# Loading each 1 MB weight buffer as two half transfers, in a hybrid encoder block on eight cores

## What was changed

Each slot is loaded by two transfers, of columns 0 to 1023 and 1024 to 2047, with a semaphore each (eight instead of four). A transfer into a buffer that held a weight slot waits for VectorE's `w_lo` of the same half only; into a buffer that held a slot of `w_ada` for the whole step, as before. ScalarE waits for its own half. VectorE waits for both halves of a slot of `w_ada`, or for one half in the last section. In memory a slot keeps its layout, 8 KB per partition, so a transfer takes 4 KB of each partition's 8 KB row.

```diff
-    raw_full = sems("raw_full", 4)
+    raw_full = sems("raw_full", 8)
...
-            if n >= 4:
-                before, j = PLAN[n - 4]
-                if before == "w":
-                    sp.wait_ge(lo_done, 2 * j + 2)
-                else:
-                    sp.wait_ge(ada_step, j + 1)
...
-            sp.dma_start(raw[n % 4][:, :], src).then_inc(raw_full[n % 4], 16)
+            for half in range(2):
+
+                if n >= 4:
+                    before, j = PLAN[n - 4]
+                    if before == "w":
+                        sp.wait_ge(lo_done, 2 * j + half + 1)
+                    elif half == 0:
+                        sp.wait_ge(ada_step, j + 1)
+                at = slice(half * PIECE, (half + 1) * PIECE)
+                sp.dma_start(raw[n % 4][:, at], src[:, at]).then_inc(raw_full[2 * (n % 4) + half], 16)
...
-            if half == 0:
-                act.wait_ge(raw_full[pos % 4], landed(pos))
+            act.wait_ge(raw_full[2 * (pos % 4) + half], landed(pos))
...
-            dve.wait_ge(raw_full[pos % 4], landed(pos))
+            for half in range(2):
+                dve.wait_ge(raw_full[2 * (pos % 4) + half], landed(pos))
...
-            dve.wait_ge(raw_full[pos % 4], landed(pos))
+            dve.wait_ge(raw_full[2 * (pos % 4) + t], landed(pos))
```

## The program it belongs to

```python
def hybrid_layer(x, c, w_ada, b_ada, norm1_w, w_in, ...):
    mod = jnp.dot(jax.nn.silu(c), w_ada) + b_ada          # 2048 x 12288
    shift1, scale1, gate1, shift2, scale2, gate2 = jnp.split(mod[:, None, :], 6, axis=-1)
    h = rms_norm(x, norm1_w) * (1.0 + scale1) + shift1
    proj = jnp.dot(h, w_in)
    qkv_dn, z_dn, beta_dn, a_dn, q_sw, kv_sw, gates = split_last(proj, IN_SIZES)
    y_dn = deltanet_branch(qkv_dn, z_dn, beta_dn, a_dn, conv_w, dn_a_log, dn_dt_bias, dn_out_norm_w)
    y_sw = window_gqa_branch(q_sw, kv_sw, q_norm_w, k_norm_w, sink)
    gate_dn, gate_sw = jnp.split(jax.nn.sigmoid(gates), 2, axis=-1)
    merged = gate_dn * jnp.dot(y_dn, w_dn_proj) + gate_sw * jnp.dot(y_sw, w_swa_proj)
    x = x + gate1 * jnp.dot(merged, w_out)
    h = rms_norm(x, norm2_w) * (1.0 + scale2) + shift2
    u = jnp.square(jax.nn.relu(jnp.dot(h, w_mlp_in)))     # 2048 x 8192
    return x + gate2 * jnp.dot(u, w_mlp_out)              # 8192 x 2048
```

## The kernel as it stood

| what | value |
|---|---|
| measured time, median of 3 runs | 1345.73 us (1342.4 to 1347.42) |
| span of the profiled execution, slowest core | 1335.6 us |
| spans of the eight cores in it | 1320.4 to 1335.6 us |
| busy: TensorE, weight load, VectorE, ScalarE, GpSimd | 85%, 73%, 77%, 48%, 6% |
| share of the DMA queue that SyncE feeds | 68.8% of 16 engines' span, 306.59 MB |
| share of GpSimd's DMA queue | 4.7%, 19.17 MB |
| chain that ended last | PE 37%, DVE 26%, DMA 24%, ACT 8% |

### Its profile

One profiled execution on the slowest core, in us unless ns is written; L12 is line 12 of the kernel. 1 busy time (PEld: TensorE's weight loads), 2 busy tenths in 40 slices (PEclk: granted clock), 3 DMA queues, 4 the chain that ended last, 5 costly groups with the idle time before them and its releaser, 6 DMA issues.

```text
span 1335.6 us, 16766 instructions; the slowest of 8 cores (1320.4 to 1335.6 us)
## 1 busy us (share of the span) xinstructions
PE 1133.4 (85%) x6686; PEld 970.2 (73%) x6686; DVE 1028.8 (77%) x1270; ACT 643.1 (48%) x905; POOL 77.8 (6%) x120
## 2 busy tenths in 40 slices
PE   0522999999999977988988989989986999999995
PEld 0322789999999956977877878868775777777774
DVE  3578658899987958677777877868877888888883
ACT  0401755544443456125144134147666776767662
POOL 0000000132211111000000000000000000000000
PEclk9955999998998997999999999999998999999997
DMA  9999486999999799144143242159995999999992
GB/s 292 338 316 339 150 278 214 278 301 311 303 302 289 251 295 304 33 158 162 70 154 128 95 175 76 66 190 313 333 314 190 314 345 336 337 337 338 338 339 84
DMA packets 47325, 326.83 MB, mean 245 GB/s; under 512 B 5632, under 2 KB 5632, under 8 KB 9744
## 3 DMA queue, kind: packets, MB, share of 16 engines
q1 hardware_dynamic: 42192, 306.59, 68.8%
q0 software_dynamic: 5056, 19.17, 4.7%
HBM read 320.50 MB, written 5.24 MB: 244 GB/s over the span
## 4 chain that ended last, share of the span: by engine, by line
PE 37%; DVE 26%; DMA 24%; ACT 8%; issue 4%; SPq 0%; POOL 0%; DVEq 0%; ACTq 0%; POOLq 0%
DMA raw<-in_wstream_dram 14%; DVE w_lo L860 11%; PE bank L1291 8%; PE bank L1292 8%; PE bank L1293 8%; DVE ada_acc L838 6%; DMA raw<-in_adastream_dram 5%; ACT w_hi L476 5%; DMA raw<-in_mostream_dram 5%; PE bank L1572 3%; PE bank L1576 2%; PE bank L1322 2%; PE bank L1566 1%; DVE conv L994 1%; DVE ada_acc L852 1%
## 5 line engine op out<-in xcount | busy, mean ns | idle before, releaser
L476 ACT ACTIVATE w_hi<-raw 128x1024 fp32r<-128x1024 f32 x408 | 412.8, 1053 | 371.0 <-DMA raw<-in_wstream_dram 262.5
L860 DVE TENSOR_TENSOR w_lo<-raw,w_hi 128x1024 fp32r<-128x1024 f32 x408 | 485.5, 1228 | 120.5 <-ACT w_hi L476 119.0
L1291 PE MATMUL bank<-w_hi,h_hi 128*128 128x512 f32 x416 | 180.4, 434 | 32.4 <-DVE w_lo L860 23.2
L838 DVE SCALAR_TENSOR_TENSOR ada_acc<-raw,csilu,ada_acc 128x2048 f32<-128x2048 f32 x75 | 176.1, 2348 | 31.7 <-DMA raw<-in_adastream_dram 29.5
L1291 PE MATMUL bank<-act_hi,w_hi 128*128 128x264 f32 (+1 forms) x640 | 186.5, 291 | 1.8 <-DVE w_lo L860 1.8
L1293 PE MATMUL bank<-act_lo,w_hi 128*128 128x264 f32 (+1 forms) x640 | 182.8, 286 | 0.0
L1292 PE MATMUL bank<-act_hi,w_lo 128*128 128x264 f32 (+1 forms) x640 | 182.6, 285 | 0.0
L1292 PE MATMUL bank<-w_hi,h_lo 128*128 128x512 f32 x416 | 169.1, 407 | 0.0
L1293 PE MATMUL bank<-w_lo,h_hi 128*128 128x512 f32 x416 | 168.9, 406 | 0.0
L1291 PEld LDWEIGHTS bank<-w_hi,h_hi 128*128 128x128 f32 x416 | 81.3, 195 | 67.2 <-DVE w_lo L860 31.5
L1291 PEld LDWEIGHTS bank<-act_hi,w_hi 128*128 128x128 f32 x640 | 123.9, 194 | 3.0 <-issue 1.9
(11 more groups left out here) (292 smaller groups left out, 1722.1 us busy)
## 6 DMA issues: line engine op xcount, KB each, us to landing
raw<-in_wstream_dram SPq DMA_DIRECT2D x172, 1024.0 KB, 8.5
raw<-in_adastream_dram SPq DMA_DIRECT2D x80, 1024.0 KB, 9.4
raw<-in_mostream_dram SPq DMA_DIRECT2D x32, 1024.0 KB, 8.7
raw<-in_adalast_dram SPq DMA_DIRECT2D x8, 1024.0 KB, 4.9
xs<-in_xT_dram POOLq DMA_DIRECT2D x1, 4224.0 KB, 44.7
dn_d<-conv POOLq DMA_DIRECT2D x16, 256.0 KB, 7.4
dm_raw<-in_unit_masks_dram POOLq DMA_DIRECT2D x1, 2560.0 KB, 17.2
k_in<-dn_d POOLq DMA_DIRECT2D x8, 256.0 KB, 4.8
```

What stands on the lines that cost most here:

```text
L476: act.activation(w_hi[q % 4][:, :], raw[pos % 4][:, half * PIECE:(half + 1) * PIECE], ACT.Copy).then_inc(hi_done, 1)
L838: dve.scalar_tensor_tensor(out=acc[:, :], in0=src[:, :], scalar=csilu[:, m:m + 1], in1=acc[:, :], op0=ALU.mult, op1=ALU.add).then_inc(ada_ ...
L860: dve.tensor_tensor(w_lo[q % 4][:, :], raw[POS_W[w] % 4][:, half * PIECE:(half + 1) * PIECE], w_hi[q % 4][:, :].bitcast(FP32), ALU.subtrac ...
L1291: pe.matmul(out, a_hi, b_hi, start=first, stop=False)
```

## Expected

The prediction took full DMA engines to bound about 565 us, and TensorE or the chain through VectorE the rest. Short rows cost 11 us, earlier handover saves 4: 7 us slower, 1353 us, range 1337 to 1380.

## Timing with the edit

The edit cost 2.0% of the run time.

The changed kernel takes 1371.16 us (median of 4 runs, 1366.47 to 1377.35) beside 1344.07 us (4 runs, 1342.36 to 1347.42) for the kernel before. The ratio is 1.0198 with a 95% interval of 1.0164 to 1.0233, so it is about 2% slower, 27 us. The forecast was 1353 us, in a range of 1337 to 1380.

What follows compares the result with a forecast made beforehand.

Steps and rivals of the forecast that it cites:

- Where the kernel is bound: Full DMA engines bound about 565 us, at up to 339 GB/s; elsewhere TensorE or the chain through VectorE sets the pace.
- the 565 us: 20-100, 100-135, 250-345, 345-400, 900-1000 and 1100-1300 us, with DMA engines 94 to 100% busy.
- The gain of the finer handover: From 400 to 560 and 1000 to 1100 us and the last loads, earlier requests and starts save perhaps 4 us.
- The cost of the short rows: Full stretches: 8 to 34 ns extra per small piece, 2 to 8% per 4 KB row; 2% taken, 11 us.
- The step that failed: Over the whole kernel: 11 us for short rows minus 4 us for the earlier handover, 7 us slower.
- the input load: Up to 46 us, its rows of 2.1 KB share the queue: 311 to 336 GB/s with it, 339 without.

## Looking back

### Why the prediction was right in its direction and too small in its size

**The main cause.** The kernel became 27 us slower (1344.07 to 1371.16 us) mainly because of where in memory each half transfer reads: it takes 4 KB out of every 8 KB. With the halves of each slot packed in memory and nothing else different, still 584 transfers of 4 KB rows with the early handover (each half's load issued as soon as VectorE is done with that half), the kernel took 1347.23 us, 1.0013 times the kernel before. So 25 of the 27 us belong to the pitch, the distance of 8 KB from one row of a transfer to the next.

**Where the kernel is bound: right for the start and the MLP.** The forecast said that nothing the engines compute changes, and that a lower rate costs time in all of the 565 us in which the DMA engines are 94 to 100% busy. The first holds: TensorE has 1135 us of work in the trace after and 1133 before. The second holds for the start and the MLP only. From 1200 to 1300 us the DMA engines are as full as before (0.99 busy) and deliver 322 GB/s instead of 339. The first weight load is issued at 126.7 us instead of 116.4 on core 4, and the MLP's loads take 284.2 instead of 271.5 us. Between these two lie the other 250 of the 565 us, and there the time was 912.7 us instead of 912.3 on average over the eight cores, since a loss and a gain cancel: with both halves of a buffer handed over together, and nothing else different, it was 924.4 us. From 250 to 400 us the rate hardly changed (300 and 303 GB/s on core 4 where it was 306 and 294), with TensorE 95 to 100% busy in both kernels.

**The gain of the finer handover: right in kind, sized a little low.** The forecast credited 4 us for requests that start and land earlier. With the same half transfers but both issued only when both halves were used, and ScalarE and VectorE waiting for both, the kernel took 1380.44 us, ratio 1.0252 instead of 1.0198, so the early handover is worth about 0.5%, 7 us, a difference that the two intervals do not quite separate. In the traces the gain lies mostly between the first weight load and the MLP (912.7 instead of 924.4 us, mean of the cores). With packed halves it cancels most of what the short rows cost: 1.0066 for one transfer per slot, handed over whole, and 1.0013 for two with the early handover. These two intervals do not overlap (1.0038 to 1.0093 and 0.9999 to 1.0026), but that pair also differs in the number of transfers.

**The cost of the short rows: near the number, by two errors that cancel.** The forecast put an added cost of 8 to 34 ns on a small piece, called that 2 to 8%, and took 2% of 565 us, 11 us. But 8 ns is 2% of the 388 ns of an 8 KB piece; of a 4 KB row's share, 194 ns, it is 4%. One transfer per slot of 4 KB rows, with the waits of the kernel before, gave 328 GB/s instead of 339 in the full stretch: 16 engines x 4096 B / 328 GB/s is 200 ns a piece, against half of the 8 KB piece's 387 ns, so 6 ns or 3% more. By that measured 3% the forecast's sum would have been 17 us. The kernel was 0.66% slower, 9 us. In its trace, averaged over the eight cores, the first weight load comes 2.3 us later, the MLP's loads take 8.0 us longer (3% of 269.0), and all that lies between, with 250 of the 565 us, adds only 1.7 us. So the percentage was too low and the stretch too long, and the agreement of 11 with 9 us is luck.

**The step that failed: the sum stopped at the length of the row.** The forecast priced a 4 KB row as one that costs the same wherever it lies, and netted 11 us against 4 to get 7. The net of these two terms was in fact about 2 us, and the term that it left out, the pitch between the rows of one transfer, was 25 us. The forecast looked for evidence in the input load, whose rows of 2.1 KB lie side by side in memory, and so could not show this. The range of 1337 to 1380 us held the result only because its upper part allowed for a cost of 8% per short row, which isn't what happened.

**What the pitch does, and what stays open.** Four pitches of the same 4 KB rows were measured. The rate of core 4 in slices of 2.5 us, from 1100 to 1200 us, swings between 218 and 418 GB/s at a pitch of 8 KB; packed (4 KB) it stays within 269 to 362, at 12 KB (the halves of neighbouring slots interleaved in memory) within 302 to 364, and at 16 KB it swings again, 213 to 405. Of the eight cores' 320 slices 80, 20, 6 and 48 are under 290 GB/s, in that order. The times follow: 2% slower at 8 KB, nothing measurable packed (1.0013) or at 12 KB (one execution, 1339.38 us beside a median of 1338.17), 1.2% slower at 16 KB. So it is not that rows fail to touch, since at 12 KB none do. In the two kernels that swing, all rows of a transfer lie an even number of 4 KB blocks apart. That they load one part of the memory at a time would explain the swings, but no run shows it. Such crowding would also have to be worse at 16 KB than at 8 KB; 1380 us or more was expected there, and 1350.89 to 1357.56 us was measured. Why stays open.

The two cores of a pair also part company a little. Over 240 us of the MLP, with the rates of 1 us slices averaged over three, cores 0 and 1, 2 and 3, 4 and 5, 6 and 7 correlate with 0.31, 0.55, 0.52 and 0.57 when packed and with 0.63, 0.76, 0.48 and 0.63 at 12 KB (there four combinations across the pairs give -0.20 to 0.25); in the kernel before it is 0.26, 0.16, 0.37 and 0.24 (over 225 us, until core 7's loads end). In the changed kernel it is -0.06, -0.28, -0.37 and -0.25, at 16 KB -0.12, -0.06, -0.04 and -0.04. So neighbours that rise and fall together elsewhere do so no longer in the kernels that swing, and at 8 KB one core tends weakly to be fast while its neighbour is slow. The Trainium skill (HBM Reference, Specifications (TRN2)) says that the two cores of a pair share one memory domain and its bandwidth. A core above 400 GB/s beside a slow neighbour fits that, but the traces do not name a memory channel.

The Trainium skill (DMA: Bandwidth & Descriptors, Latency and other measured facts) reports copies within the memory whose rate falls as the row pitch grows over large powers of two, 207 GB/s at 512 KiB, 164 at 2 MiB and 103 at 4 MiB, and is 214 with 4 KiB added to the 4 MiB; it calls aliasing of memory channels an inference. Here the same sign shows at 8 and 16 KB, far below those pitches, and a pitch of 12 KB is free of it.

**Uneven cores.** Part of the 25 us comes through the slowest core. In the profiled executions the cores of the changed kernel end between 1345.3 and 1366.9 us, and those with packed halves between 1337.1 and 1343.6 us. Over four executions of the changed kernel the slowest core ends 11.8 us after the mean of the eight, over seven of the packed one 4.4 us; the means themselves are 1358.0 and 1340.8 us. So about 17 of the 25 us are in the mean core and 7 in the spread. The metric is the slowest core, so a rate that favours one core over another costs more than its mean tells.

### What to carry to other kernels

When a load is split, look at what each part reads in memory and not only at the size of its rows: cutting columns out of contiguous rows turns one sequential read into strided ones, and when the weights are laid out by the host anyway, packing each part contiguously needs no work on the chip and here gave back 25 us. In a profile, a lower GB/s at an unchanged DMA share of 0.99 says that the same traffic keeps the engines busy for longer; looking at that rate in slices of 2.5 us tells a steady cost per row from swings that go with the placement in memory. Before a lower rate is priced over a stretch with full DMA engines, look whether TensorE is nearly full there too: with one transfer of short rows per slot, everything between the first weight load and the MLP, with 250 us of such stretches, added only 1.7 us. It is no free pass: at the still lower rate of the change, without its early handover, that part added 12 us. A finer handover gave only about 0.5% here, so it must not cost any rate.

### What the runs showed of the hardware that was not expected

- Rows of 4 KB read at a pitch of 8 KB: 321 to 322 GB/s per core with all eight cores loading, in swings of 218 to 418; packed 328 to 330, at a pitch of 12 KB 332 to 333, at 16 KB 321 to 326, rows of 8 KB 337 to 339 (core 4, 1100 to 1300 us). The 12 and 16 KB kernels ran in a later session, in which the kernel before was 0.5% faster too (a median of 1338.17 us instead of 1345.13).
- A single core reaches over 400 GB/s in a slice of 2.5 us while all eight load (up to 418 from 1100 to 1200 us), and there does so only at pitches of 8 and 16 KB. In the kernel before, core 6 reaches 423 GB/s in the slice before 1300 us, when the loads of its neighbour, core 7, have ended.
- Two transfers of 64 partitions each, queued one behind the other, move 221 GB/s together where transfers to 128 partitions move 339, with the DMA engines equally full; the kernel took 1638.34 us.
- 292 more transfers with their landings show no cost: 1.0013 with 584 transfers and the early handover, against 1.0066 with 292 and without it, a gain of 0.53% where the early handover alone is worth about 0.54% (1.0252 less 1.0198). That is an estimate from two differences; no run changed the number of transfers alone.
